# Own tokens loaded in smaller first pieces, with the undilated V made first

### What does this kernel compute?

```python
proj = x @ w_in          # q | k | v | gate | conv h | conv B | conv C | conv gate | merge gates
# mixer B: 3 head groups, (window, dilation) = (128,1), (512,4), (2048,16)
for gi, (window, dilation) in enumerate(ATT_GROUPS):
    o, l = dilated_window_attention(q[:, :, gi], k[:, :, gi], v[:, :, gi], window, dilation)
att = sum(softmax(lses) * outs)
y_att = (att * silu(g_att)) @ w_att_out
# mixer A: short gated convolution
y_conv = (b_c * causal_short_conv(c_c * h_c, conv_w) * silu(g_conv)) @ w_conv_out
out = (g_c * y_conv + g_a * y_att) @ w_o
return layer_norm(alpha * x + out)
```

### Which lines change?

The first two pieces of own tokens are loaded in two halves of 256 tokens each. The scheduler learns that `("xO", 0)` and `("xO", 1)` stand for two names each (`parts`), so that whoever reads a whole piece waits for both halves; V of dilation 1 waits for the one half that its block of 128 tokens lies in. In each round V of dilation 1 comes first, then K and Q, then V of dilation 4, and the weight blocks of the two V's change places in the order of loads.

```diff
@@ class Sched
+        self.parts = {}
...
+        reads = [q for r in reads for q in self.parts.get(r, (r,))]
         for r in reads:
             need(self.lastw.get(r), "raw")
@@ def build
         n_xO = [("xO", w) for w in range(4)]
+        for w in range(2):
+            S.parts[("xO", w)] = [("xOa", w), ("xOb", w)]
+        n_xO = [("xOa", 0), ("xOb", 0), ("xOa", 1), ("xOb", 1), ("xO", 2), ("xO", 3)]
...
-        order = [("v", 0, 1), ("qk", 0, 1), ("v", 0, 0), ("v", 0, 2), ("qk", 0, 2), ("qk", 0, 0), ("ga", 0),
+        order = [("v", 0, 0), ("qk", 0, 1), ("v", 0, 1), ("v", 0, 2), ("qk", 0, 2), ("qk", 0, 0), ("ga", 0),
...
@@ def vblock(g, b)
             end = st + 127 * d + 1
+            if d == 1 and 0 < kb <= 8:
+                return [(("xOa", "xOb")[st % 512 // 256], st // 512)], src, slice(st, end, d)
...
-        def load_x(own, i):
-            t, src, nm = (xO, xosrc, "xO") if own else (xH, xhsrc, "xH")
-            S.add("pool", lambda e: [e.dma_start(out=t[:, :, 512 * i:512 * (i + 1)], in_=src[:, :, 512 * i:512 * (i + 1)])],
-                  writes=[(nm, i)], dma=f"{nm}{i}")
+        def load_x(own, i, nm=None, c0=0, n=512):
+            t, src = (xO, xosrc) if own else (xH, xhsrc)
+            nm = nm or ("xO" if own else "xH")
+            sl = slice(512 * i + c0, 512 * i + c0 + n)
+            S.add("pool", lambda e: [e.dma_start(out=t[:, :, sl], in_=src[:, :, sl])], writes=[(nm, i)], dma=f"{nm}{i}")
...
         load_next()
-        load_x(True, 0)
+        load_x(True, 0, "xOa", 0, 256)
+        load_x(True, 0, "xOb", 256, 256)
         load_next()
         load_next()
-        load_x(True, 1)
+        load_x(True, 1, "xOa", 0, 256)
+        load_x(True, 1, "xOb", 256, 256)
         load_x(True, 2)
...
         for w in range(4):
+            run(v_jobs(0, 0, [p1[1 + 2 * w], p1[2 + 2 * w]]))
+            run([job(8.0, k_job, 0, 1 + w), job(8.0, q_job, 0, w)])
             run(v_jobs(0, 1, [p4[2 * (w + 1)], p4[2 * (w + 1) + 1]]))
-            run([job(8.0, k_job, 0, 1 + w), job(8.0, q_job, 0, w)])
-            run(v_jobs(0, 0, [p1[1 + 2 * w], p1[2 + 2 * w]]))
```

### What did one profiled run look like?

One profiled execution on the slowest core, in us unless ns is written; L12 is line 12 of the kernel. 1 busy time (PEld: TensorE's weight loads), 2 busy tenths in 40 slices (PEclk: granted clock), 3 DMA queues, 4 the chain that ended last, 5 costly groups with the idle time before them and its releaser, 6 DMA issues.

```text
span 947.4 us, 15606 instructions; the slowest of 8 cores (944.7 to 947.4 us)
## 1 busy us (share of the span) xinstructions
PE 896.1 (95%) x5814; PEld 500.9 (53%) x5904; DVE 467.8 (49%) x682; ACT 372.6 (39%) x546; POOL 74.6 (8%) x85
## 2 busy tenths in 40 slices
PE   3999999999999999999999999999999999999980
PEld 2786765459585775555544444444444444444430
DVE  3233455745274455744675444555633333334775
ACT  0203348852655227756642222223322222222663
POOL 4000000000000000000000000000000000000554
PEclk9999999999999999999999999999999999999996
DMA  8996121111200212112141222222572222000684
GB/s 129 159 167 82 23 28 30 23 24 24 46 13 6 41 24 34 24 23 46 23 68 25 43 45 29 39 40 31 93 171 39 39 40 39 1 1 23 205 255 162
DMA packets 21641, 55.81 MB, mean 59 GB/s; under 512 B 1728, under 2 KB 9920, under 8 KB 21184
## 3 DMA queue, kind: packets, MB, share of 16 engines
q0 software_dynamic: 16528, 36.97, 26.6%
q1 hardware_dynamic: 5040, 17.85, 5.9%
HBM read 83.39 MB, written 8.39 MB: 97 GB/s over the span
## 4 chain that ended last, share of the span: by engine, by line
PE 87%; DMA 4%; ACT 3%; issue 3%; DVE 2%; POOL 1%; POOLq 0%; DVEq 0%; SPq 0%; ACTq 0%
PE pp L414 80%; PE pp L607 4%; PE pp L579 3%; DMA xt<-xtok 2%; DMA xO<-xo 1%; ACT ob L811 1%; ACT junk L777 1%; DVE ys L769 1%; POOL ob L826 1%; DVE sd L790 0%; DVE ob L821 0%; ACT PT L585 0%; ACT Uacc L635 0%; ACT sa L784 0%; POOLq L102 0%
## 5 line engine op out<-in xcount | busy, mean ns | idle before, releaser
L414 PE MATMUL pp<-xO,wr 128*128 128x512 bf16 x2363 | 530.4, 379 | 5.4 <-issue 2.4
L414 PEld LDWEIGHTS pp<-xO,wr 128*128 128x128 bf16 x2432 | 234.8, 98 | 280.6 <-issue 4.2
L585 ACT ACTIVATE PT<-pp 128x1024 bf16<-128x1024 f32 x96 | 93.0, 1021 | 95.4 <-PE pp L579 86.7
L414 PE MATMUL pp<-wr,xO 128*128 128x256 bf16 x768 | 88.5, 277 | 15.9 <-DMA xO<-xo 15.9
L414 PEld LDWEIGHTS pp<-wr,xO 128*128 128x128 bf16 x768 | 81.5, 120 | 21.9 <-issue 16.0
L432 DVE CAST V<-pp 128x512 bf16<-128x512 f32 (+1 forms) x70 | 47.8, 683 | 91.5 <-PE pp L414 91.4
L334 POOL DMA_DIRECT2D wr<-ws x54 | 29.0, 537 | 756.5 <-PE pp L414 599.5
L739 DVE TENSOR_TENSOR mS<-pp,gcS 128x512 f32<-128x512 f32 x32 | 22.1, 691 | 116.1 <-PE pp L414 116.1
L628 DVE TENSOR_TENSOR Uacc<-Uacc,pp 128x512 f32<-128x512 f32 x64 | 52.9, 869 | 51.9 <-PE pp L607 51.6
L594 DVE TENSOR_TENSOR PT<-PT,mk_bf 128x1024 bf16<-128x1024 bf16 x96 | 65.4, 691 | 25.5 <-ACT PT L585 23.5
L448 ACT ACTIVATE KT<-pp 128x512 bf16<-128x512 f32 x72 | 41.5, 583 | 76.0 <-PE pp L414 75.8
(11 more groups left out here) (55 smaller groups left out, 663.1 us busy)
## 6 DMA issues: line engine op xcount, KB each, us to landing
wr<-ws POOLq DMA_DIRECT2D x42, 512.0 KB, 6.0
xt<-xtok SPq DMA_DIRECT2D x16, 512.0 KB, 6.5
out<-ob SPq DMA_DIRECT2D x15, 512.0 KB, 3.9
xO<-xo POOLq DMA_DIRECT2D x4, 1024.0 KB, 27.3
xH<-xh POOLq DMA_DIRECT2D x4, 1024.0 KB, 57.1
wr<-ws POOLq DMA_DIRECT2D x8, 384.0 KB, 6.0
wo<-wo POOLq DMA_DIRECT2D x2, 1024.0 KB, 19.7
wr<-ws POOLq DMA_DIRECT2D x4, 256.0 KB, 3.9
```

What stands on the lines that cost most here:

```text
L414: inst = e.matmul(ps[bank][:, c0:c0 + n], lhs[k], rhs[k], start=(k == 0), stop=(k == len(lhs) - 1))
L585: S.add("act", lambda e: e.activation(out=PT[h][:, :], in_=pp[h][:, :], func=AF.Exp), writes=[("PT", h)], banks=[2 * h, 2 * h + 1])
```

### What were the times without the change?

| what | value |
|---|---|
| time, median of 3 runs | 948.56 us (948.48 to 950.81) |
| the profiled execution's own time | 949.12 us |
| its span on the slowest core | 947.4 us |
| spans of the eight cores | 944.7 to 947.4 us |
| TensorE (PE) busy | 896.1 us, 95% |
| VectorE (DVE) / ScalarE (ACT) busy | 467.8 us, 49% / 372.6 us, 39% |
| chain that ended last | PE 87%, DMA 4%, ACT 3%, issue 3%, DVE 2% |
| loads of a piece of own tokens (`xO<-xo`) | 4 of 1024 KB |
| packets, all queues | 21641, 55.81 MB |

### Faster or slower?

The edit hardly moved the run time (+0.39%).

The changed kernel takes 952.46 us (median of five runs, 952.29 to 953.26), the kernel before 948.6 us; the ratio is 1.0039, with a 95% interval of 1.0028 to 1.0050. The change makes the kernel slower, by 3.9 us. (Three more runs of the changed kernel, in which the cores of one die had a lower clock, are left out of these and of all later times and ratios, as are such runs of the other kernels.)

What follows compares the result with a forecast made beforehand. The prediction took TensorE to bound the span almost throughout, waiting for loads in the first 40 us. A 2.1 us gain less 1.3 us packet delay left 0.8 us off 948.6 us: 947.8 us, range 945.9 to 951.8.

Steps and rivals of the forecast that it cites:

- The first matmul comes near 12.7 us instead of 15.9: Start of the span: the first matmul needs half a piece less, 0.52 MB or 3.2 us, and starts near 12.7 us.
- The second piece is complete near 28.5 us as before: First 40 us: the second half of the second piece lands near 28.5 us, since bytes ahead are the same.
- the old mean rate of the queue: Load queue before the change, 16 to 29 us: 2.16 MB moved at 166 GB/s, used to time the loads.
- Shorter packets delay it by 1.3 us, at worst 8: Loads of the first two pieces: packets half as long, twice as many; 1.3 us delay estimated, some 8 us at worst.
- its worst case of 954.5 us: Strongest way to slower: 100 ns per half packet against 128 per whole, second piece some 8 us late; slower: 0.13.
- one V pair less, 1.75 us: Work after the last wait for own tokens: 8.7 us instead of 10.4, as one V pair of 1.75 us is done.
- the margin: Before the change, the second piece lands 0.3 us before its first use at 28.8 us; counted in the 2.1 us gain.
- The slow first matmuls: Start of TensorE's work: 16 matmuls took 3.7 us, later 32 take 3.6; this slowness was to hide in the waits.
- It ends within 0.3%: Whole kernel: time within 0.3% of the kernel before, chance 0.79; faster by over 0.3% had 0.08, slower 0.13.

### Why was the prediction wrong?

The main cause of the measured 3.9 us is where the half loads read. A half takes 1 KB out of every 8 KB row of the array of own tokens; with that, the 16 DMA engines ended their shares of the second piece 6.5 us apart in the mean of the cores (1.6 us before), its last engine at 32.5 us instead of 28.4, and TensorE waited for it. With each half lying together in memory, and the loads, their packets and the order of the work otherwise unchanged, the last engine ended at 28.7 us and the kernel took 947.27 us, 1.3 us less than the kernel before beside it.

- *The first matmul comes near 12.7 us instead of 15.9, by half a piece less to load.* The direction was right: 13.9 to 14.7 us by core, 1.9 us earlier in the mean of the cores. The size fits where the halves are read from a dense source, 11.3 to 13.0 us, or from padded rows, 11.8 to 13.2.
- *The second piece is complete near 28.5 us as before, because the bytes ahead of it are the same.* This step failed: the piece was complete at 32.5 us (mean of the cores), 4.1 us later than before. The bytes are the same, but the queue was slower with them (140 GB/s instead of 149 from 2 to 28 us, mean of the cores), and the mean of the 16 engines' ends came at 29.2 us instead of 27.4. The larger part, 2.3 us, is that a load counts as landed when the slowest of the 16 is done, and that one came 3.3 us behind the mean instead of 1.0. I took the old mean rate of the queue for the time of its last engine. That holds while the engines keep together, as they did before (27.3 to 29.3 us on core 5), and not when they read like this (25.7 to 33.3 us on the same core).
- *Shorter packets delay it by 1.3 us, at worst 8.* The suspected cost was not the one that acted. Four thousand packets of 512 bytes in place of two thousand of 1 KB, read from a dense source, delayed the second piece by 0.3 us (28.7 against 28.4), which is the packets' cost less whatever the dense source gave back. The term should have been 4.1 us, of which the dense source takes away 3.8; that is the price of the addresses, which the prediction didn't look at: it read the write side of the copy alone. So its worst case of 954.5 us came nearer to the 952.46 us measured than its forecast of 947.8, but by another cause.
- *After the last wait one V pair less, 1.75 us, has to be done, so 2.1 us are gained with the margin.* The 1.75 us were right. In the mean of the cores the last wait's load was 4.1 us later and attention started 2.2 us later, a difference of 1.9 us; and with the halves in the old order of work attention started at 84.81 us, 2.0 us later than in the changed kernel. With the new order alone, whole pieces and no early start, there was nothing to gain, and the kernel took the time of the one before (ratio 1.0003).
- *The slow first matmuls hide in the waits.* So they did, but the prediction missed that a wait in the middle can bring the slow matmuls back. On core 5, which ended last, a wait of 3.27 us was followed by a granted clock of 0.52, the lower level (1.2 of 2.4 GHz), and 16 matmuls took 3.42 us instead of 1.91, 1.5 us of the 3.8 us by which its attention started later. On core 7 the matmuls were as slow after a wait of 2.01 us, and it cost about as much. Core 1 waited 3.44 us and its 16 matmuls took 1.91.
- *It ends within 0.3%, 945.9 to 951.8 us.* It ended 0.39% slower. How the 3.9 us divide over the cores is known in part. In the two profiled executions the mean core starts attention 2.2 us later and its span grows by 2.3 us (946.2 to 948.6), while core 5 starts attention 3.8 us later and takes the place of core 0 as the slowest; core 0 had been the slowest by its last projection, which took 59.4 us against 57.2 to 58.1 on the other cores. Over more runs the mean core loses more than these two profiles show: its span is 948.9 us in the five runs of the changed kernel and 945.5 in eighteen of the kernel before that were taken with the experiments.

The Trainium skill, "DMA: Bandwidth & Descriptors", section "Latency and other measured facts", reports copies whose rows lie at large power-of-two pitches (a pitch is the distance from one row's start to the next) as slow, and a few KB of padding as the cure, and it calls the mechanism an inference. Its pitches are from 512 KB up. The traces here agree in part. Neighbouring partitions read 8 KB apart here, and the eight rows of one partition lie 1 MB apart; rows padded to 9 KB, which makes that 1.125 MB, cut the spread from 6.5 to 3.3 us, and reading without gaps cut it to 2.0. But whole pieces, 2 KB out of every row at the same pitches, spread by 1.6 us only. How memory is divided so that some engines suffer and others don't, no run here shows.

The same page of the Trainium skill, section "Why a DMA increments its semaphore by 16 and not by 1", says that only the full count means that all data has landed. The trace agrees: on core 5 the sixteenth engine ended at 33.3 us, and the matmul that waited started at 33.56.

### What carries over to other kernels?

A load that is split to be there sooner must be looked at on both sides: what runs it writes, and what runs it reads at which pitch. Before you cut along the contiguous dimension of the source, lay the pieces out one after the other in memory. And read the end of a load from its last engine, not from the bytes moved per microsecond: on core 5 the queue moved 141 GB/s instead of 143 up to 28 us, and TensorE got the piece 4 us late.

### What did the runs show of the hardware?

- A 512-byte packet took 60 ns in the median and a 1 KB packet 98 ns, in the changed kernel, so two halves take 120 ns where one whole takes 98. From a dense source the 2048 extra packets put the second piece back by 0.3 us and the whole piece behind it by 1.7 us (36.75 against 35.06 us, mean of the cores); how much of that the packets cost was not measured apart from the source.
- Once apart, the engines stay apart. In the changed kernel the later loads are whole pieces again, yet on core 5 the last piece of the tokens ahead landed from 72.1 to 79.4 us by engine, while on the same core of the kernel before it took 75.5 to 77.1. It cost nothing there: no matmul of that core waited for the tokens ahead.
- After a wait in the middle of work the clock fell on some cores and not on others. In the changed kernel the granted clock was 0.52 for the next 3.2 us on core 5, after 3.27 us of waiting, and 0.74 from 34.7 to 39.4 us on core 7, after 2.01 us; on core 1 after 3.44 us and on core 2 after 2.14 us the matmuls were at their full pace (16 in 1.91 us). The rows don't show what tells them apart.
